# Where the buffers of a hybrid encoder layer start in their SBUF partition

## The chip, the cores and the metric

One core of one Trainium2 chip runs the whole layer in one launch. The metric is the device time of one execution in microseconds (us). TensorE is called PE for its matmuls and PEld for its weight loads, VectorE is DVE, ScalarE is ACT, GpSimd is POOL, and SyncE is SP.

## The reference

The layer works on x of 512 tokens by 1024 channels in float32. FFN 1 comes first, then a mixer in which attention and a gated recurrence (HGRN2) run side by side, then FFN 2 and a last norm:

```python
x = x + 0.5 * swiglu(rmsnorm(x, ffn1_norm_g), w_gate, w_up, w_down)      # 1024 -> 2816 -> 1024
h = rmsnorm(x, mix_norm_g)
aq, ak, av, hq, hff, hfb, hi, hg, ga, gb = split_columns(h @ w_in)
y_attn = axial_gqa_attention(aq, ak, av, ...) @ w_branch_attn
y_hgrn = hgrn2_bidirectional(hq, hff, hfb, hi, hg, ...) @ w_branch_hgrn
x = x + (sigmoid(ga) * y_attn + sigmoid(gb) * y_hgrn) @ w_out
x = x + 0.5 * swiglu(rmsnorm(x, ffn2_norm_g), w_gate, w_up, w_down)
return rmsnorm(x, final_norm_g)
```

## The kernel before

**Data.** All activations lie transposed, with 128 channels on the partitions and the 512 tokens along the partition, so that one tile of 512 float32 numbers is 2048 bytes long. Weights come from DRAM as a stream of units, in the fixed order up1, down1, proj, gates, branch, wout, up2, down2 (`STREAMS`, L50). One unit holds the weights of one output tile of 128 channels (for the down stages half of one).

**The split product.** A product of float32 precision is made from three matmuls in the type float32r. Weights and activations are each split into a high and a low part, and `product` (L972 to L982) issues, for each tile of 128 input channels, high times high (L978), high weights times low activations (L979) and low weights times high activations (L980). Each of them has 128x128 stationary weights and 512 moving columns, and so reads one moving tile of 2048 bytes from each partition. A unit of up, proj, gates and wout has 8 input tiles and so 24 such matmuls, a unit of down has 11 and so 33, and a unit of branch has 4 for each of its two banks and so 24.

**What each stage streams through PE.** The moving operands of up, proj and gates are `h_hi` and `h_lo`; of down `g_hi` and `g_lo`; of branch `ya_hi`, `ya_lo` and `yb`; of wout `m_hi` and `m_lo`. There are 44 units in each up stage, 16 in each down stage, 26 in proj, 16 in gates, 8 in branch and 8 in wout.

**How a unit is fed.** SP loads it into one of two slots of `raw` (L220) once DVE is done with that slot's last unit. ACT copies it rounded into `w_hi` (L356), DVE subtracts and writes `w_lo` (L640), three units ahead of PE. `w_hi` and `w_lo` have four slots each.

**The mixer.** While the proj units run, 16 attention items (scores L1057, transposes L1066, weighted values L1076) are put between them. Then come eight steps, one for each HGRN head, in which PE (L1157 to L1197), ACT, POOL and DVE pass the work to each other, with the 16 gate units spread between them. These matmuls are in plain float32, and each appears as two instructions in the trace. Their order on every engine is written out by hand.

**Where the arrays lie.** `sb` (L85) places arrays one behind the other in the partition, each at a multiple of 32 bytes; the first one starts at byte 16,512, which is 128 past a multiple of 256. `xT`, `h_hi`, `h_lo`, `raw`, `w_hi`, `w_lo`, `rs`, `sq_sum` and `sq` come first (L91 to L97). Each of them, each tile in them and each slot of `raw` and of the weights is a multiple of 256 bytes long, so all of these start 128 bytes past a multiple of 256; they are called the fixed buffers below. Then come `small` (ones and identity, L98) and some 16 arrays of 4 to 168 bytes (L100 to L111), and last the region of 96 KiB, which starts at byte 130,112, 64 bytes past a multiple of 256. Within it `at` (L119) places the stage buffers at multiples of 1 KiB, one stage's over another's: `g_hi`, `g_lo`, `ya_hi`, `ya_lo`, `yb`, `m_hi`, `m_lo` and nearly all of the mixer's tiles. So these all start 64 bytes past a multiple of 256.

Of the kernel before, what the change touches and what calls it, by code (L numbers as in the profile page):

```python
# [25 lines left out]
F32R = mybir.dt.float32r  # L26
# [6 lines left out]
P = 128  # L33
D, S, FF = 1024, 512, 2816
# [6 lines left out]
KT = D // P  # L41
# [3 lines left out]
DW = FT // 2 * P  # L45
RAW_SLOTS, W_SLOTS, AHEAD = 2, 4, 3
PAIRS = HH // 2


STREAMS = [("up1", 2 * FT, UW), ("down1", 2 * KT, DW), ("proj", 26, UW), ("gates", 2 * KT, UW),  # L50
# [30 lines left out]
def build(nc, xT_in, up1, down1, proj, gates, branch, wout, up2, down2, mix_const, small_const, gains, lb_logits, x_spill, outT):  # L81


    with ExitStack() as ctx:
        def sb(name, shape, dt=F32):  # L85
            return ctx.enter_context(nc.sbuf_tensor(name, shape, dt))
# [1 line left out]
        def sem(name):  # L88
            return ctx.enter_context(nc.semaphore(name))

        xT = sb("xT", [P, KT, S])  # L91
        h_hi, h_lo = sb("h_hi", [P, KT, S], F32R), sb("h_lo", [P, KT, S], F32R)
        raw = sb("raw", [P, RAW_SLOTS, DW])
        w_hi, w_lo = sb("w_hi", [P, W_SLOTS, DW], F32R), sb("w_lo", [P, W_SLOTS, DW], F32R)
        rs = sb("rs", [P, S])
        sq_sum = sb("sq_sum", [P, S])
        sq = sb("sq", [P, S])  # L97
        small = sb("small", [P, 2 * P])  # L98
        ones, ident = small[:, 0:P], small[:, P:2 * P]
        norm_v, norm_y, norm_t = (sb(n, [P, ST]) for n in ("norm_v", "norm_y", "norm_t"))  # L100
# [10 lines left out]
        b_last = sb("b_last", [P, NCH + 2])  # L111


        REGION = 96 * 1024
        region_at = -(-nc.sbuf_base // 32) * 32
        sb("region", [P, REGION // 4 + 8])
        ffn_words = 2 * FT * S

        def at(name, kib, shape, dt=F32):  # L119
            n = 4 * int(np.prod(shape[1:]))  # L120
            assert kib * 1024 + n <= REGION, name
            return nc.alloc_sbuf_tensor_at(name, shape, dt, offset=region_at + int(kib * 1024))
# [5 lines left out]
        forget = at("forget", 0, [P, HH, S])  # L128
        yb = at("yb", 0, [P, 2 * PAIRS, S], F32R)
        ya_hi, ya_lo = at("ya_hi", 16, [P, 4, S], F32R), at("ya_lo", 24, [P, 4, S], F32R)  # L130
# [207 lines left out]
        def _(act):  # L338
# [9 lines left out]
            def split_hi(cst, it=0, width=None):  # L348

                if isinstance(it, int):  # L350
                    if cst + 4 * it > last:
                        return
                    width = WIDTH[cst + 4 * it]
                act.wait_ge(raw_loaded[cst % 2], 16 * (cst // 2 + 1) + 32 * it)
                act.wait_ge(unit_done, cst + 1 + 4 * it)
                A(w_hi[:, cst % 4, 0:width], raw[:, cst % 2, 0:width], ACT.Copy).then_inc(hi_done, 1)  # L356
# [171 lines left out]
            def norm_exp(t):  # L528

                act.wait_ge(oms_done, t + 1)  # L530
                A(o_ms[:], ps[:, 6, :], ACT.Copy, bias=EPS).then_inc(oeps_done, 1)
                act.wait_ge(oeps_done, t + 1)
                A(o_rs[:], o_ms[:], ACT.Ln).then_inc(act_seq, 1)
                act.wait_ge(act_seq, 5 + t + 1)
                A(o_rs[:], o_rs[:], ACT.Exp, scale=-0.5).then_inc(or_done, 1)

            def yb_hi(t):
                act.wait_ge(on_done, t + 1)
                A(yb[:, 2 * t, :], o_u[:], ACT.Copy).then_inc(ybhi_done, 1)
# [45 lines left out]
            split_hi(gate_base + GATES_LAST[0] + AHEAD)  # L585
            norm_exp(PAIRS - 1)
            yb_hi(PAIRS - 1)
            split_hi(gate_base + GATES_LAST[1] + AHEAD)
# [28 lines left out]
        def _(dve):  # L617
# [199 lines left out]
            def gate_evac(g):  # L817

                if g == 0:
                    dve.wait_ge(spilled, 16)  # L820
                dve.wait_ge(unit_done, gate_base + g + 1 + W_CREDIT)
                tt(gate_at[g], ps[:, g % 2, :], rs[:], ALU.mult).then_inc(proj_read, 1)
# [23 lines left out]
            def normalize(t):  # L846

                dve.wait_ge(or_done, t + 1)
                link(newton(o_rs[:], o_ms[:], o_u[:]))
                link(stt(o_t[:], o_t[:], gain[:, 34 + t:35 + t], o_rs[:], ALU.mult, ALU.mult))  # L850
                tt(o_u[:], o_t[:], hgate[:, t, :], ALU.mult).then_inc(on_done, 1)
                dve.wait_ge(on_done, t + 1)

            def yb_lo(t):
                dve.wait_ge(ybhi_done, t + 1)
                tt(yb[:, 2 * t + 1, :], o_u[:], yb[:, 2 * t, :].bitcast(F32), ALU.subtract).then_inc(yblo_done, 1)
                dve.wait_ge(yblo_done, t + 1)
# [72 lines left out]
            gate_evac(g0)  # L930
            normalize(PAIRS - 1)
            yb_lo(PAIRS - 1)
            gate_evac(g1)
# [35 lines left out]
        def _(pe):  # L969
# [160 lines left out]
            def gate_unit(g):  # L1130
                cst = BASE["gates"] + g
                pe.wait_ge(lo_done, cst + 1 + RAW_CREDIT)
                pe.wait_ge(proj_read, len(PROJ) + g + 1)
                h_unit(g % 2, cst).then_inc(unit_done, 1)
# [10 lines left out]
            def mean_square(t):  # L1145
                pe.wait_ge(osq_done, t + 1)
                pe.wait_ge(kn_done, min(2 * t + 3, HH))
                T.matmul(ps[:, 6, :], c["head_mean"], o_ms[:], start=True, stop=True).then_inc(oms_done, 1)
# [65 lines left out]
            gate_unit(GATES_LAST[0])  # L1214
            mean_square(PAIRS - 1)
            gate_unit(GATES_LAST[1])
# [116 lines left out]
```

## Time and profile before

| | |
|---|---|
| median of 3 runs | 1279.48 us (1275.96 to 1281.13) |
| profiled execution | span 1278.4 us, from its first to its last instruction |
| its own time beside the span | not listed apart from the span |
| PE busy | 1227.4 us (96%) in 5792 matmuls |
| PEld, DVE, ACT, POOL busy | 1003.9, 685.6, 423.3, 121.4 us |
| DMA | 109.79 MB, mean 86 GB/s |

A busy PE only says that some matmul was on its way: matmuls overlap, and the trace gives each of the large ones about 390 ns although they follow each other more closely. What tells how fast PE works is the distance from the start of one to the start of the next, and this is how it is read below: from the first and the last start in a stretch and the number between them.

### The profile page before, as it was taken

To read this page: it belongs to the slowest core of one execution; us is meant where nothing else is said; L and a number is where in the kernel's file an instruction comes from. 1 tells how busy PE (TensorE), PEld (TensorE's weight loads), DVE (VectorE), ACT (ScalarE), POOL (GpSimd) and SP (SyncE) were. 2 spreads that over 40 slices of the span, in tenths; PEclk is the share of its full clock that TensorE was granted. 3 is DMA by queue.
4 is the path that set the end of the run, shared out by engine and by line. 5 is a ranking of instruction groups with operands and counts; after the bars stand their busy time and mean duration, and the time that the engine had idled before them with its cause. 6 is when DMAs were issued, how large, how long until landed. Compare 5 with 4: busy or idle time off the path is not lost.

```text
span 1278.4 us, 15682 instructions
## 1 busy us (share of the span) xinstructions
PE 1227.4 (96%) x5792; PEld 1003.9 (79%) x5792; DVE 685.6 (54%) x855; ACT 423.3 (33%) x585; POOL 121.4 (9%) x93
## 2 busy tenths in 40 slices
PE   6999999999999999999887899999999999999995
PEld 5788888888887778778786878788888888888883
DVE  4755555533326744544988776665655555542213
ACT  4322222322223332335543532543322222222220
POOL 3000000001001200000533330002000000000011
PEclk9999999999999999999969689999999999999997
DMA  4322222322223211111210102242322222342201
GB/s 170 115 98 98 98 98 98 122 99 91 84 103 130 96 50 67 50 51 50 66 34 17 34 17 80 85 165 84 98 97 88 96 97 98 105 135 91 90 23 66
DMA packets 28841, 109.79 MB, mean 86 GB/s; under 512 B 3456, under 2 KB 3584, under 8 KB 28416
## 3 DMA queue, kind: packets, MB, share of 16 engines
q1 hardware_dynamic: 26784, 101.72, 23.9%
q10 hardware_dynamic: 2016, 7.50, 1.6%
q8 instruction: 28, 0.46, 0.1%
q14 instruction: 13, 0.11, 0.0%
HBM read 105.02 MB, written 4.19 MB: 85 GB/s over the span
## 4 chain that ended last, share of the span: by engine, by line
PE 92%; DVE 5%; issue 1%; ACT 1%; ACTq 0%; DMA 0%; DVEq 0%; SPq 0%
PE ps L978 27%; PE ps L979 27%; PE ps L980 27%; PE ps L1076 2%; PE ps L1194 2%; PE ps L1197 2%; PE ps L1057 1%; PE ps L1066 1%; DVE state L912 1%; PE ps L1178 1%; DVE w_lo L628 0%; DVE xT L628 0%; DVE b_cum L628 0%; PE ps L1007 0%; PE ps L1128 0%
## 5 line engine op out<-in xcount | busy, mean ns | idle before, releaser
L978 PE MATMUL ps<-h_hi,w_hi 128*128 128x512 f32 x1040 | 416.3, 400 | 13.1 <-DVE w_lo L628 9.8
L979 PE MATMUL ps<-h_lo,w_hi 128*128 128x512 f32 x1040 | 408.0, 392 | 0.0
L980 PE MATMUL ps<-h_hi,w_lo 128*128 128x512 f32 x1040 | 407.4, 392 | 0.0
L628 DVE TENSOR_TENSOR w_lo<-raw,w_hi 128x1024 fp32r<-128x1024 f32 (+1 forms) x178 | 233.9, 1315 | 150.8 <-ACT w_hi L356 150.3
L978 PEld LDWEIGHTS ps<-h_hi,w_hi 128*128 128x128 f32 x1040 | 197.1, 189 | 69.2 <-issue 14.0
L356 ACT ACTIVATE w_hi<-raw 128x1024 fp32r<-128x1024 f32 (+1 forms) x178 | 197.2, 1110 | 124.9 <-PE ps L980 122.6
L980 PEld LDWEIGHTS ps<-h_hi,w_lo 128*128 128x128 f32 x1040 | 197.0, 189 | 42.3
L979 PEld LDWEIGHTS ps<-h_lo,w_hi 128*128 128x128 f32 x1040 | 197.4, 190 | 41.7 <-issue 1.9
L980 PE MATMUL ps<-g_hi,w_lo 128*128 128x512 f32 x352 | 138.7, 394 | 0.0
L978 PE MATMUL ps<-g_hi,w_hi 128*128 128x512 f32 x352 | 138.7, 394 | 0.0
L979 PE MATMUL ps<-g_lo,w_hi 128*128 128x512 f32 x352 | 138.7, 394 | 0.0
L384 ACT ACTIVATE g_hi<-un 128x512 f32 (+1 forms) x44 | 27.9, 635 | 249.5 <-DVE un L628 249.5
L628 DVE TENSOR_TENSOR un<-ps,rs 128x512 f32<-128x512 f32 x44 | 30.4, 691 | 119.8 <-PE ps L980 119.8
L980 PEld LDWEIGHTS ps<-g_hi,w_lo 128*128 128x128 f32 x352 | 65.8, 187 | 16.3
L978 PEld LDWEIGHTS ps<-g_hi,w_hi 128*128 128x128 f32 x352 | 65.8, 187 | 16.3
L979 PEld LDWEIGHTS ps<-g_lo,w_hi 128*128 128x128 f32 x352 | 65.8, 187 | 16.3
L631 DVE SCALAR_TENSOR_TENSOR xT<-ps,xT 128x512 f32 (+1 forms) x24 | 16.6, 692 | 100.9 <-PE ps L980 100.9
L364 ACT ACTIVATE sq<-xT 128x512 f32 (+1 forms) x24 | 15.2, 633 | 155.7 <-DVE xT L631 155.7
L240 POOL COPY sq_sum<-sq 128x512 f32<-128x512 f32 x3 | 1.8, 611 | 594.6 <-ACT sq L364 594.6
L628 DVE TENSOR_TENSOR g_lo<-un,g_hi 128x512 f32 (+1 forms) x44 | 30.5, 692 | 39.3 <-ACT g_hi L384 39.3
L1194 PE MATMUL ps<-sc_m,v_h 128*64 128x128 f32 x128 | 30.4, 382 | 18.3 <-DVE state L912 18.3
L243 POOL TENSOR_TENSOR sq_sum<-sq_sum,sq 128x512 f32<-128x512 f32 x20 | 25.9, 1294 | 214.8 <-ACT sq L364 214.8
(219 smaller groups left out, 1230.1 us busy)
## 6 DMA issues: line engine op xcount, KB each, us to landing
raw<-up_dram SPq DMA_DIRECT2D x88, 512.0 KB, 3.3
raw<-down_dram SPq DMA_DIRECT2D x32, 704.0 KB, 4.0
raw<-proj_dram SPq DMA_DIRECT2D x26, 512.0 KB, 3.2
raw<-gates_dram SPq DMA_DIRECT2D x16, 512.0 KB, 3.2
raw<-branch_dram SPq DMA_DIRECT2D x8, 512.0 KB, 3.3
raw<-wout_dram SPq DMA_DIRECT2D x8, 512.0 KB, 3.3
xT<-xT_dram ACTq DMA_DIRECT2D x8, 256.0 KB, 7.0
x_spill_dram<-xT ACTq DMA_DIRECT2D x1, 2048.0 KB, 7.5
```

The source lines that it names most:

```text
L243: nc.gpsimd.tensor_tensor(sq_sum[:], sq_sum[:], sq[:], ALU.add).then_inc(sum_done, 1)
L356: A(w_hi[:, cst % 4, 0:width], raw[:, cst % 2, 0:width], ACT.Copy).then_inc(hi_done, 1)
L364: A(sq[:], xT[:, n, :], ACT.Square).then_inc(sq_done, 1)
L384: A(g_hi[:, 2 * it + q, :], un[:], ACT.Copy).then_inc(ghi_done, 1)
L628: return V.tensor_tensor(out, a, b, op)
L631: return V.scalar_tensor_tensor(out, a, s, b, op0, op1)
L978: T.matmul(ps[:, bank, :], w_hi[:, slot, cols], moving_hi(j), start=start and j == 0, stop=False)
L979: T.matmul(ps[:, bank, :], w_hi[:, slot, cols], moving_lo(j), start=False, stop=False)
L980: ins = T.matmul(ps[:, bank, :], w_lo[:, slot, cols], moving_hi(j), start=False, stop=stop and j == tiles - 1)
L1076: ins = T.matmul(ps[:, 6, HD * a:HD * (a + 1)], prob_t[:, a, j, :], v_a[:, j, HD * a:HD * (a + 1)], start=j == 0, stop=j == ST - 1)
L1194: T.matmul(ps[rows, 7, cols], v_t, sc_m[:, d, cols], start=d == 0, stop=False)
L1197: ins = T.matmul(ps[rows, 7, cc], state[:, :, n], b_cum[h % 3][:, cc], start=False, stop=n == 4 * j + 3)
```

## The change

The small arrays are placed first. Behind them an array `to_line`, which nothing reads or writes, fills the partition up to byte 18,688, a multiple of 256. The large buffers follow in their old order and then the region, at byte 130,304. `small` starts at byte 16,512 now, and so it still lies 128 bytes past a multiple of 256. No instruction is added, removed or moved.

```diff
+LINE = 256
...
-        xT = sb("xT", [P, KT, S])
-        h_hi, h_lo = sb("h_hi", [P, KT, S], F32R), sb("h_lo", [P, KT, S], F32R)
-        raw = sb("raw", [P, RAW_SLOTS, DW])
-        w_hi, w_lo = sb("w_hi", [P, W_SLOTS, DW], F32R), sb("w_lo", [P, W_SLOTS, DW], F32R)
-        rs = sb("rs", [P, S])
-        sq_sum = sb("sq_sum", [P, S])
-        sq = sb("sq", [P, S])
         small = sb("small", [P, 2 * P])
...
+        pad_at = -(-nc.sbuf_base // 32) * 32
+        big_at = -(-(pad_at + 32) // LINE) * LINE
+        sb("to_line", [P, (big_at - pad_at) // 4])
+        xT = sb("xT", [P, KT, S])
+        h_hi, h_lo = sb("h_hi", [P, KT, S], F32R), sb("h_lo", [P, KT, S], F32R)
+        raw = sb("raw", [P, RAW_SLOTS, DW])
+        w_hi, w_lo = sb("w_hi", [P, W_SLOTS, DW], F32R), sb("w_lo", [P, W_SLOTS, DW], F32R)
+        rs = sb("rs", [P, S])
+        sq_sum = sb("sq_sum", [P, S])
+        sq = sb("sq", [P, S])
...
         REGION = 96 * 1024
-        region_at = -(-nc.sbuf_base // 32) * 32
-        sb("region", [P, REGION // 4 + 8])
+        region_at = nc.sbuf_base
+        sb("region", [P, REGION // 4])
+        assert big_at % LINE == 0 and region_at % LINE == 0
```

## Rows read from the trace of the kernel before

**Rows 1.** The page: busy time of each engine, and the chain by engine

```profile
PE 1227.4 (96%) x5792; PEld 1003.9 (79%) x5792; DVE 685.6 (54%) x855; ACT 423.3 (33%) x585; POOL 121.4 (9%) x93
...
PE 92%; DVE 5%; issue 1%; ACT 1%; ACTq 0%; DMA 0%; DVEq 0%; SPq 0%
```

**Rows 2.** Chain's shares by line: 38 to 268, 384 to 605, 914 to 1254 us

```profile
by line: PE ps L980 33.4%; PE ps L978 33.3%; PE ps L979 33.3%
...
by line: PE ps L978 23.1%; PE ps L980 21.6%; PE ps L979 21.5%; PE ps L1076 11.8%; PE ps L1057 7.7%; PE ps L1066 6.4%; PE ps L1128 2.0%; PE ps L1122 1.9%; PE ps L1115 1.1%; PE ps L1087 0.7%; PE ps L1007 0.4%; DVE rs L663 0.3%; DVE v_tmp L628
...
by line: PE ps L978 33.4%; PE ps L980 33.4%; PE ps L979 33.3%
```

**Rows 3.** Line L978 in up1, down2, wout, branch: count, durations, first and last start

```profile
L978 PE MATMUL ps<-h_hi,w_hi x294: 389/389/389, 44.2 to 243.5; 128*128 128x512 f32 x147
...
L978 PE MATMUL ps<-g_hi,w_hi x158: 394/394/394, 1144.0 to 1253.9; 128*128 128x512 f32 x158
...
L978 PE MATMUL ps<-m_hi,w_hi x43: 394/394/394, 860.1 to 889.5; 128*128 128x512 f32 x43
...
L978 PE MATMUL ps<-yb,w_hi x28: 394/394/394, 807.6 to 843.3; 128*128 128x512 f32 x28
L978 PE MATMUL ps<-ya_hi,w_hi x27: 394/394/394, 806.9 to 844.7; 128*128 128x512 f32 x27
```

**Rows 4.** Windows, PE: stretch, length, busy (count), granted clock, DMA share, GB/s

```profile
647.30:649.00 1.70, 1.70 (x4) 0.50 0.00 0
44.00:244.00 200.00, 200.00 (x884) 1.00 0.32 105
1144.00:1254.00 110.00, 110.00 (x473) 1.00 0.21 69
```

**Rows 5.** Timeline, PE, from 647.8 us: start, duration, instruction

```profile
647.80 0.63 PE L979 MATMUL ps<-h_lo,w_hi 128*128 128x512 f32 x1
648.23 0.63 PE L980 MATMUL ps<-h_hi,w_lo 128*128 128x512 f32 x1
648.66 0.62 PE L978 MATMUL ps<-h_hi,w_hi 128*128 128x512 f32 x1
649.09 0.43 PE L979 MATMUL ps<-h_lo,w_hi 128*128 128x512 f32 x1
```

**Rows 6.** The chain in order of time: start, length, plain float32 matmuls

```profile
390.24 0.87 PE ps L1007 x2
...
398.81 0.86 PE ps L1122 x2
```

**Rows 7.** Groups by line and form, DVE and ACT: busy, mean ns, idle before

```profile
L628 DVE TENSOR_TENSOR un<-un,gn 128x512 f32<-128x512 f32 x44 | 30.4, 692 | 1.5
...
L631 DVE SCALAR_TENSOR_TENSOR xT<-ps,xT 128x512 f32 x20 | 13.8, 692 | 65.5 <-PE ps L980 65.5
...
L384 ACT ACTIVATE g_hi<-un 128x512 f32 x40 | 25.4, 635 | 226.9 <-DVE un L628 226.9
...
L364 ACT ACTIVATE sq<-xT 128x512 f32 x20 | 12.7, 633 | 114.6 <-DVE xT L631 114.6
```

**Rows 8.** Line L978, weight loads in up2: durations min/median/max, first and last start

```profile
L978 PEld LDWEIGHTS ps<-h_hi,w_hi x294: 187/188/188, 914.4 to 1113.6; 128*128 128x128 f32 x147
```

**Rows 9.** Windows, all engines, up1: stretch, length, PE, PEld, DVE, ACT, POOL

```profile
37.60:268.00 230.40, 230.40 (x1016) 190.42 (x1015) 129.76 (x153) 71.35 (x88) 0.00 (x0) 1.00 0.31 104
```

**Rows 10.** Waits and DMA issues: a unit's rounding; median us to landing

```profile
ACT w_hi L356 <- PE ps L980: 122.6, 56, 4.8
...
raw<-up_dram SPq DMA_DIRECT2D x88, 512.0 KB, 3.3
```

**Rows 11.** The chain at the gate stage's start: the transfer on it

```profile
617.08 3.44 DMA raw<-gates_dram
```

**Rows 12.** Stretch 640 to 800: chain by line; groups by line (mean ns)

```profile
by line: PE ps L1194 14.4%; PE ps L1197 14.1%; PE ps L978 12.9%; PE ps L979 11.4%; PE ps L980 11.2%; issue 8.7%; DVE state L912 8.6%; PE ps L1178 6.0%; PE ps L1148 2.1%; DVE b_cum L628 1.9%; DVE o_u L628 1.1%; DVE o_rs L631 1.1%; DVE o_t L6
...
L978 PE MATMUL ps<-h_hi,w_hi 128*128 128x512 f32 x82 | 36.3, 443 | 0.0
```

## The prediction

> **What bounds the kernel now.** I read the busy times and the chain first. PE is busy for 96% of the span and 92% of the chain that ended last is PE's [rows 1]. Then the chain by stretch: from 38 to 268 us (up1) and from 914 to 1254 us (up2 and most of down2) it holds nothing but the three lines of the split product, a third each, and from 384 to 605 us (proj with attention) these three still make 66% and PE's other lines nearly all of the rest [rows 2]. So in these stretches the time is the number of matmuls times the distance from one to the next, and the third view is that distance.
>
> Line L978 is every third matmul of a unit. In up1 it starts 294 times from 44.2 to 243.5 us: 199.3 / 293 / 3 = 226.7 ns for each matmul. In down2 it starts 158 times from 1144.0 to 1253.9 us: 109.9 / 157 / 3 = 233.3 ns. In wout it is 29.4 / 42 / 3 = 233.3 ns, and in branch, where the two banks have 55 such starts from 806.9 to 844.7 us, 37.8 / 54 / 3 = 233.3 ns [rows 3]. The shape is the same in all of them and so is the granted clock, 1.00 [rows 4], which is 2.4 GHz. One column a clock would be 512 / 2.4 = 213.3 ns, so 13.4 ns are lost on each matmul of up and 20.0 ns on each of down, wout and branch. What divides the two kinds is where the moving tile starts: `h_hi` and `h_lo` are fixed buffers, 128 bytes past a multiple of 256, and all the others lie in the region, 64 bytes past one. The weights are the same fixed buffers in both.
>
> At the other clock nothing is lost. After a gate unit's start at 647 us the granted clock is 0.50 [rows 4], that is 1.2 GHz, and the three distances from 647.80 to 649.09 us are 430 ns on average, where 512 / 1.2 is 426.7 [rows 5]. Here the moving tile is a fixed buffer too. A cost that each instruction pays would show here as well. A limit on how fast the tile is read, which PE only meets at its full rate, would not.
>
> **The reading that I take.** The loss has a size that fits the addresses. A tile of 2048 bytes that starts 128 bytes past a multiple of 256 ends 128 bytes before the next one, and one that starts 64 past it ends 192 before it. If a read went on to the end of the last block of 256 bytes that it touches, it would take as long as 2048 + 128 = 2176 bytes or 2048 + 192 = 2240 bytes. At 4 bytes a clock that is 544 or 560 clocks, which at 2.4 GHz is 226.7 or 233.3 ns: both measured distances, with nothing fitted. A tile that starts on a multiple of 256 ends on one, and nothing is left over: 213.3 ns. This is an inference from two offsets, and offset 0 isn't in the trace.
>
> **The change part by part.** It moves addresses and nothing else: no instruction, wait, transfer or place in a queue (SP's and POOL's among them) changes, and `to_line` is never touched.
>
> *Moving tiles at offset 0.* The distance becomes 213.3 ns and what an instruction costs by itself. Plain float32 matmuls of 512 columns bound that cost: the chain gives two of them 0.87 us (moving operand in a fixed buffer) and 0.86 us (in the region) [rows 6], so 430 to 435 ns each. If these take two clocks a column (426.7 ns), 3 to 8 ns are over, rounding included, for a matmul of twice the length. I bound it by 0 and 6 ns and take 2, nearer to the half-clock rows, where about 3 are over with a rounding of as much. So I take 215.3 ns, with ends at 213.3 and 219.3. This saves 11.4 ns (7.4 to 13.4) on a matmul whose moving tile was in a fixed buffer and 18.0 ns (14.0 to 20.0) on one from the region.
>
> The Trainium skill, in "TensorE: Matmul & The Clock Gate", section "Back-to-back issue gap", gives N / 2.4 + 2.5 ns, or 215.8 ns for 512 columns; no stretch of this trace shows that distance, its nearest being 226.7. By that figure the sum below would be 57.0 us.
>
> *The sum, over matmuls on the path.* Up: 2 x 44 units x 24 = 2112, some 10 of them at half clock, so 2100 x 11.4 = 23.9 us. Down: 2 x 16 x 33 = 1056 x 18.0 = 19.0 us. Branch and wout: 16 units x 24 = 384 x 18.0 = 6.9 us. Proj: 26 x 24 = 624 x 11.4 = 7.1 us, all of it counted, because PE has the chain there. Gates: from 640 to 800 us the split product is 35.5% of the chain, 57 us, and L978 starts 82 times with a mean duration of 443 ns where 389 is a full-clock matmul's and about 630 a half-clock one's [rows 3, 5, 12]. So about 54 / 241 = 22% of 246 matmuls run at half clock and gain nothing, and 192 x 11.4 = 2.2 us is saved. Heads 0 to 7 wait for DVE's scan right behind this work, but the scan itself waits for PE, so I count it in full. The earlier gate units lie beside DVE's work and count as nothing. Together: 59.1 us. Against the profiled span this gives 1278.4 - 59.1 = 1219.3; the median stands 1.1 us above that span, and gives 1220.4, so 1220.
>
> With 213.3 ns the same terms are 28.1, 21.1, 7.7, 8.4 and 2.6: 67.9 us, or 1212. With 219.3 ns they are 15.5, 14.8, 5.4, 4.6 and 1.4: 41.7 us, or 1238.
>
> *What could stop PE from going faster.* A unit of up would take 24 x 215.3 ns = 5.2 us. DVE works 129.8 of 230.4 us there and ACT 71.4 [rows 9]; at 5% less time both stay under 60% busy. ACT waits for PE before rounding a unit, 56 times [rows 10], so it is ahead of it, and a unit lands 3.3 us after its issue [rows 10] while two slots give it more than 5. A weight load takes 188 ns [rows 8], under every distance above, if only by 25 ns at 213.3.
>
> *DVE, ACT, POOL.* A 128x512 product on region tiles takes DVE 692 ns, and one on PSUM and a fixed buffer 692; ACT takes 635 and 633 ns [rows 7]. At 64 and 128 the address does nothing, so I cost it at 0, bounded by the 2 ns between these rows either way. POOL is off the chain [rows 1] and its cover is PE's work; were that cover gone, its 121 us would count, but no row makes it wait for another address.
>
> *Plain float32 matmuls.* 0.86 and 0.87 us for the two offsets [rows 6]: 0, with 5 ns a matmul either way as the bound. Of 5792 matmuls [rows 1] 4560 are the product's; of the other 1232 I put half on the path: 3 us.
>
> *DMA.* Raw's rows in SBUF start elsewhere too. One transfer of 3.44 us is on the chain, where 3.3 is usual [rows 10, 11]: 0, bounded by 0.2 us either way.
>
> **The rivals.**
>
> *The block is 128 bytes (B).* Then an offset of 128 is already aligned, the 13.4 ns of the up stages are something else, and only the region's tiles gain, the 6.7 ns between 233.3 and 226.7 [rows 3]: (1056 + 384) x 6.67 = 9.6 us, so 1270. For it: only a difference of 6.7 ns is shown to go with the address. Against it: 13.4 ns must then be a constant that vanishes at half clock and happens to equal 32 columns.
>
> *Slower (C).* The two distances also fit a cost of the first, partial block: 192 bytes at offset 64 and 128 bytes at offset 128, streamed once more before the rest flows. Its place is the start of each tile's read, and a tile on the multiple would have a whole first block of 256 bytes: 576 clocks, 240.0 ns. That is +13.3 ns on up, proj and gates (2100 + 624 + 192) and +6.7 ns on 1440 others: 38.9 + 9.6 = 48.5 us, so 1328. It decides when the distance at offset 0 is over 226.7 ns. Against it: the engine would restart at every tile even where the data lie best, and such a cost is harder to hide at half clock.
>
> *No change (D).* The difference belongs to the stages, or to 64-byte lines, and all the starts are alike: 1279.5. Against it, four stages of different loads fall into two sharp values by the buffer's place. The Trainium skill, in "SBUF — State Buffer", section "Specifications (TRN2)", gives lines of 16 bytes; by that all starts before and after are on a line, and the time would stay at 1279.5. The trace's two distances speak against 16 bytes being the whole story.
>
> That the change doesn't do what it says is ruled out by its sizes: every buffer behind `to_line` is a multiple of 256 long, and the region's start is asserted.
>
> **How the numbers follow.** The reading above: 0.75; B 0.11; C 0.06; D 0.08. The likeliest case's own range is 1208 to 1241, its two ends with 3 us for the smaller bounds; I give it 0.71 of its 0.75. To reach 8 in 10 the range takes in B with 2 us of margin and a little below: 1207 to 1272. About 0.5% is what a measurement of this kernel can tell from no change, 6 us. Faster: 0.75 and nearly all of B, 0.85; the same: D and the rest of B, 0.09; slower: C, 0.06.
>
> **What would show it right or wrong.** Right: L978's starts 646 ns apart in up and in down alike, so that the two kinds no longer differ; the half-clock distances still 427 ns; the same counts everywhere; PE's share of the chain still above 90%. B: 680 ns in both. C: 720 ns in both. D: 680 and 700 as before. If the distances shrink but the span doesn't, the weights' feed is late: the wait of PE for `w_lo` would appear in the up stages, where there is none now. If gates or heads eat their part, the loss is under 3 us.

## The result and the profile after

The changed kernel takes 1268.65 us (median of 6, 1266.24 to 1270.64) against 1279.77 us before (median of 6): the ratio is 0.992, with a 95% interval of 0.990 to 0.994. So it is faster by 0.8%, 11 us, where 59 were forecast. Its profiled execution has a span of 1268.4 us, 10.0 less than before, and took 1270.24 us.

The page of the changed kernel, busy time of each engine and the chain by engine, beside [rows 1]:

```profile
PE 1216.4 (96%) x5792; PEld 1004.1 (79%) x5792; DVE 685.8 (54%) x855; ACT 422.6 (33%) x585; POOL 122.0 (10%) x93
...
PE 91%; DVE 5%; issue 1%; ACT 1%; ACTq 0%; DMA 0%; DVEq 0%; SPq 0%
```

The counts are the same and so is the picture; PE is busy for 11 us less. Where the time came from is seen in the distances, as in [rows 3]. The first matmul of each triple is line L985 now. The view of that line in up1, up2, down2, wout and branch (count, durations in ns, first and last start in us) reads:

```profile
L985 PE MATMUL ps<-h_hi,w_hi x295: 389/389/389, 43.6 to 243.5; 128*128 128x512 f32 x148
...
L985 PE MATMUL ps<-h_hi,w_hi x295: 389/389/389, 913.8 to 1113.7; 128*128 128x512 f32 x148
...
L985 PE MATMUL ps<-g_hi,w_hi x163: 389/389/389, 1134.8 to 1244.9; 128*128 128x512 f32 x163
...
L985 PE MATMUL ps<-m_hi,w_hi x45: 389/389/389, 854.8 to 884.7; 128*128 128x512 f32 x45
...
L985 PE MATMUL ps<-yb,w_hi x26: 389/389/389, 805.1 to 838.5; 128*128 128x512 f32 x26
L985 PE MATMUL ps<-ya_hi,w_hi x26: 389/389/389, 806.5 to 839.8; 128*128 128x512 f32 x26
```

Up is unchanged: 199.9 / 294 / 3 = 226.6 ns. Down is 110.1 / 162 / 3 = 226.5 ns where it was 233.3, wout 29.9 / 44 / 3 = 226.5, and branch (52 starts from 805.1 to 839.8 us) 34.7 / 51 / 3 = 226.8. The stages that streamed from the region have come down to up's distance, and up has not moved. 1440 matmuls by 6.67 ns are 9.6 us, and the span fell by 10.0, so this is the whole gain.

The groups by line and form of DVE and ACT (busy us, mean ns, idle before), beside [rows 7], and the chain's plain float32 pairs and transfer, beside [rows 6, 11]:

```profile
L635 DVE TENSOR_TENSOR un<-un,gn 128x512 f32<-128x512 f32 x44 | 30.5, 692 | 1.5
...
L391 ACT ACTIVATE g_hi<-un 128x512 f32 x40 | 25.3, 632 | 226.9 <-DVE un L635 226.9
...
L638 DVE SCALAR_TENSOR_TENSOR xT<-ps,xT 128x512 f32 x20 | 13.8, 692 | 61.6 <-PE ps L987 61.6
...
L371 ACT ACTIVATE sq<-xT 128x512 f32 x20 | 12.7, 633 | 110.7 <-DVE xT L638 110.7
```

```profile
386.79 0.88 PE ps L1014 x2
395.32 0.86 PE ps L1129 x2
...
613.12 3.42 DMA raw<-gates_dram
```

None of these operations has moved by more than 3 ns, and neither the plain float32 pairs nor the transfer by more than 20.

### The profile page after: what moved, and what is told of

It reads as the page before. It is cut to its first block, busy times and chain, and to the rows that moved or that the text cites. A ratio compares the mean times of both kernels' runs of the same rounds, so it can differ in the third digit from the quotient of the medians.

```text
span 1268.4 us, 15682 instructions
## 1 busy us (share of the span) xinstructions
PE 1216.4 (96%) x5792; PEld 1004.1 (79%) x5792; DVE 685.8 (54%) x855; ACT 422.6 (33%) x585; POOL 122.0 (10%) x93
## 4 chain that ended last, share of the span: by engine, by line
PE 91%; DVE 5%; issue 1%; ACT 1%; ACTq 0%; DMA 0%; DVEq 0%; SPq 0%
PE ps L985 27%; PE ps L987 27%; PE ps L986 27%; PE ps L1083 2%; PE ps L1204 2%; PE ps L1201 2%; PE ps L1064 1%; PE ps L1073 1%; DVE state L919 1%; PE ps L1185 1%; DVE w_lo L635 1%; DVE xT L635 1%; DVE b_cum L635 0%; PE ps L1014 0%; PE ps L1129 0%
## 5 line engine op out<-in xcount | busy, mean ns | idle before, releaser
L985 PE MATMUL ps<-h_hi,w_hi 128*128 128x512 f32 x1040 | 416.2, 400 | 13.1 <-DVE w_lo L635 9.9
L986 PE MATMUL ps<-h_lo,w_hi 128*128 128x512 f32 x1040 | 408.0, 392 | 0.0
L987 PE MATMUL ps<-h_hi,w_lo 128*128 128x512 f32 x1040 | 407.8, 392 | 0.0
L985 PEld LDWEIGHTS ps<-h_hi,w_hi 128*128 128x128 f32 x1040 | 197.5, 190 | 68.6 <-issue 13.8
L987 PEld LDWEIGHTS ps<-h_hi,w_lo 128*128 128x128 f32 x1040 | 197.1, 189 | 42.4
L986 PEld LDWEIGHTS ps<-h_lo,w_hi 128*128 128x128 f32 x1040 | 197.5, 190 | 41.9 <-issue 1.9
L985 PE MATMUL ps<-g_hi,w_hi 128*128 128x512 f32 x352 | 136.9, 389 | 0.0
L986 PE MATMUL ps<-g_lo,w_hi 128*128 128x512 f32 x352 | 136.9, 389 | 0.0
L987 PE MATMUL ps<-g_hi,w_lo 128*128 128x512 f32 x352 | 136.9, 389 | 0.0
L986 PEld LDWEIGHTS ps<-g_lo,w_hi 128*128 128x128 f32 x352 | 66.1, 188 | 13.8
L985 PEld LDWEIGHTS ps<-g_hi,w_hi 128*128 128x128 f32 x352 | 66.1, 188 | 13.7
L987 PEld LDWEIGHTS ps<-g_hi,w_lo 128*128 128x128 f32 x352 | 66.1, 188 | 13.6
```

The lines of the kernel that those rows point to most:

```text
L985: T.matmul(ps[:, bank, :], w_hi[:, slot, cols], moving_hi(j), start=start and j == 0, stop=False)
L986: T.matmul(ps[:, bank, :], w_hi[:, slot, cols], moving_lo(j), start=False, stop=False)
L987: ins = T.matmul(ps[:, bank, :], w_lo[:, slot, cols], moving_hi(j), start=False, stop=stop and j == tiles - 1)
```

## The experiments

In all of them the distance is worked out as above, from the first and the last start of a line in a stretch. "Places" are byte offsets past a multiple of 256 in the partition. Where no number of runs is given the time is that of a single run, and the argument rests on the distances in its trace. "..." marks lines of an edit that are left out.

**The region alone.** The kernel before, in its old order, with only the region moved by 64 bytes, to 128.

```diff
-        region_at = -(-nc.sbuf_base // 32) * 32
+        region_at = -(-nc.sbuf_base // 128) * 128
...
```

> The kernel before, with only the region moved by 64 bytes, so that it too starts 128 bytes past a multiple of 256. Theory 1 (a moving tile has to start on a multiple of 128 bytes; the 13.3 ns that remain on every split-product matmul have another cause): 226.7 ns from one matmul to the next in every stage, 680 ns between starts of L978 in down, branch and wout as in up, and 1440 x 6.67 ns = 9.6 us saved, so about 1269 us, the same as the changed kernel. Theory of 256-byte blocks (the changed kernel's gain needs offset 0): down, branch and wout would not reach 226.7 ns, or the time would stay above the changed kernel's by some us.

It took 1269.27 us (median of 5), ratio 0.992 (0.991 to 0.994): the changed kernel's time. The down stage, line L979 here:

```profile
L979 PE MATMUL ps<-g_hi,w_hi x148: 389/389/389, 1140.0 to 1240.0; 128*128 128x512 f32 x148
```

That is 100.0 / 147 / 3 = 226.8 ns. The shift of the region carries the whole gain; reordering the small arrays and moving the fixed buffers from 128 to 0 gave nothing. A multiple of 256 is not needed.

**The weights alone.** `w_hi` and `w_lo` at 64, all moving tiles at 0.

```diff
+        sb("off64", [P, 16])
         w_hi, w_lo = sb("w_hi", [P, W_SLOTS, DW], F32R), sb("w_lo", [P, W_SLOTS, DW], F32R)
+        sb("on256", [P, 48])
```

> The changed kernel with w_hi and w_lo alone moved to 64 bytes past a multiple of 256, all moving tiles still on a multiple. Theory 1 (only the moving tile's start counts): 226.7 ns everywhere, about 1269 us. Rival (what counts is where moving tile and weights lie to each other: equal offsets in up before and everywhere after, unequal ones in down, branch and wout before): 233.3 ns in all stages, 4356 matmuls on the path x 6.67 = 29 us more, about 1298 us. A third, that weights off the 128-byte grid load more slowly: the weight load's 188 ns would grow.

It took 1296.83 us. Line L987 in up1 and in down2, weight loads (PEld) and matmuls:

```profile
L987 PEld LDWEIGHTS ps<-h_hi,w_hi x286: 188/188/188, 44.0 to 243.5; 128*128 128x128 f32 x143
L987 PE MATMUL ps<-h_hi,w_hi x286: 393/396/398, 44.3 to 243.8; 128*128 128x512 f32 x143
...
L987 PE MATMUL ps<-g_hi,w_hi x150: 393/396/398, 1160.1 to 1264.4; 128*128 128x512 f32 x150
```

199.5 / 285 / 3 = 233.3 ns in up, 104.3 / 149 / 3 = 233.3 in down. The moving tiles all lie at 0, and still every stage has the slow distance. So the moving tile's own place was never the point: before the change `h_hi` lay at 128 as `w_hi` did, and the region at 64. The load itself takes 188 ns as ever [rows 8].

**Other places of the moving tiles.** `h_hi` at 16 and `h_lo` at 132 (the expectation counts from multiples of 128 and so has 4); `g_hi`, `ya_hi` and `yb` at 32; `g_lo`, `ya_lo` and both `m` at 96. The weights stay at 0.

```diff
-        h_hi, h_lo = sb("h_hi", [P, KT, S], F32R), sb("h_lo", [P, KT, S], F32R)
+        h_space = [sb(n, [P, KT * S + 32], F32R) for n in ("h_hi", "h_lo")]
+        h_hi, h_lo = (t[:, w:w + KT * S].rearrange("p (a b) -> p a b", b=S) for t, w in zip(h_space, (4, 1)))
...
+            off = 32 if kib < 24 else 96
-            return nc.alloc_sbuf_tensor_at(name, shape, dt, offset=region_at + int(kib * 1024))
+            return nc.alloc_sbuf_tensor_at(name, shape, dt, offset=region_at + int(kib * 1024) + off)
```

> The changed kernel with moving tiles at other offsets past a multiple of 128: h_hi 16, h_lo 4, g_hi, ya_hi and yb 32, g_lo, ya_lo, m_hi and m_lo 96 bytes. Theory 1 in its form 'the read runs on to the end of the last block of 128 bytes' gives (128 - offset) / 4 columns more than the 544 clocks at offset 0: 238.3 ns after a matmul that streams h_hi, 239.6 after h_lo, 236.7 after g_hi, 230.0 after g_lo and m; about 1314 us. Rival (aligned to 128 or not, two values only): 233.3 ns everywhere, 1268.7 + 4356 x 6.67 ns = 1298 us. Rival (steps of 64 bytes, of which offset 64 was the middle one): 240.0 ns for 4, 16 and 32, 233.3 for 96.

It took 1289.89 us, and none of the three forecasts is met. The timeline of PE in wout (both moving parts at 96) and in up1 (16 and 132), start and duration in us:

```profile
870.09 0.39 PE L987 MATMUL ps<-m_hi,w_hi 128*128 128x512 f32 x1
870.32 0.40 PE L988 MATMUL ps<-m_lo,w_hi 128*128 128x512 f32 x1
870.56 0.39 PE L989 MATMUL ps<-m_hi,w_lo 128*128 128x512 f32 x1
870.79 0.39 PE L987 MATMUL ps<-m_hi,w_hi 128*128 128x512 f32 x1
```

```profile
99.68 0.39 PE L987 MATMUL ps<-h_hi,w_hi 128*128 128x512 f32 x1
99.91 0.40 PE L988 MATMUL ps<-h_lo,w_hi 128*128 128x512 f32 x1
100.15 0.39 PE L989 MATMUL ps<-h_hi,w_lo 128*128 128x512 f32 x1
100.38 0.39 PE L987 MATMUL ps<-h_hi,w_hi 128*128 128x512 f32 x1
```

A triple at 96 takes 0.70 us by these rows, and over wout, where L987 starts 64 times from 855.4 to 899.5 us, it is 44.1 / 63 / 3 = 233.3 ns a matmul, which is what 64 took before the change. A read that ran on to the end of its block of 256 or of 128 bytes would have given 230.0 either way. So the loss does not grow and shrink with the offset as the forecast's formula has it. In up1, with places that differ within a triple, the three distances are 230, 240 and 230 ns by these rows; over the stretch, with 289 starts of L987 from 44.2 to 243.9 us, the mean is 199.7 / 288 / 3 = 231.1 ns.

**Two matmuls of 256 columns.** For the 13.3 ns that are left even where all lie alike.

```diff
...
+                    halves = (slice(0, S // 2), slice(S // 2, S))
+                    for n, half in enumerate(halves):
+                        T.matmul(ps[:, bank, half], w_hi[:, slot, cols], moving_hi(j)[:, half], start=first and n == 0, stop=False)
...
```

> The changed kernel with each split-product matmul issued as two of 256 columns with the same weights, for the 13.3 ns that remain over 512 columns at 2.4 GHz. If they are paid once by each instruction: 106.7 + 13.3 = 120.0 ns for each half, 240 for both, 13.3 ns x some 4290 = 57 us more, about 1326 us. If they go with the bytes read (17 clocks for 16 columns): 113.3 ns for each half and the time stays at about 1269 us. If the weight loads bound it, the halves come at their rate, whatever that is: the plain float32 matmuls of this trace come 112 ns apart.

It took 1326.59 us. L988, two of six matmuls now, starts 556 times in up1:

```profile
L988 PE MATMUL ps<-h_hi,w_hi x556: 283/283/283, 44.3 to 243.9; 128*128 128x256 f32 x186
```

199.6 / 555 / 3 = 119.9 ns for 256 columns, which are 106.7 ns at one a clock. So each matmul, with its weight load, loses 13.2 ns with 256 columns as with 512. The forecast's third case, that the loads themselves set this pace, is not excluded by this run.

**All at 64 or 192.** Fixed buffers and weights at 64, the region at 192.

```diff
+        sb("off64", [P, 16])
         xT = sb("xT", [P, KT, S])
...
+        sb("off128", [P, 32])
         region_at = nc.sbuf_base
...
```

> The changed kernel with all fixed buffers, the weights too, 64 bytes past a multiple of 256, and the region 192 past it: nothing lies on a multiple of 128, but moving tiles and weights lie alike to it. Theory 2 (formed after the runs with other weight and tile offsets: the weight load for the next matmul takes turns with the moving tile's read, for 32 clocks of 2.4 GHz where both lie alike to 128 bytes and 48 where they don't): 226.7 ns in all stages, about 1269 us. Rival (each of the two has to be on the grid by itself): 233.3 ns or more everywhere, 1298 us or above. Rival (alike to 256 bytes): 226.7 ns in up, 233.3 in down, branch and wout, 1279 us.

It took 1275.79 us. Line L987 in up1 and down2:

```profile
L987 PE MATMUL ps<-h_hi,w_hi x295: 389/389/389, 44.0 to 243.9; 128*128 128x512 f32 x148
...
L987 PE MATMUL ps<-g_hi,w_hi x143: 392/398/398, 1145.0 to 1244.4; 128*128 128x512 f32 x143
```

Up has 226.6 ns with nothing on a multiple of 128: being alike is enough. Down has 99.4 / 142 / 3 = 233.3 ns, with 128 bytes between moving tiles and weights. So the distance from moving tile to weights counts, and 128 is not alike: this is the third forecast. It rules out the 128-byte block of rival B too.

**The weights 256 bytes further.**

```diff
+        sb("off256", [P, 64])
         w_hi, w_lo = sb("w_hi", [P, W_SLOTS, DW], F32R), sb("w_lo", [P, W_SLOTS, DW], F32R)
+        sb("on512", [P, 64])
```

> The changed kernel with w_hi and w_lo moved by 256 bytes against all moving tiles. Theory 3 (what counts is whether moving tiles and weights lie alike to a grid; 64, 128 and 192 bytes apart have been seen to cost 6.7 ns more, and 32 and 96 too): with a grid of 256 bytes 226.7 ns everywhere and about 1269 us; with a grid of 512 bytes 233.3 ns everywhere and about 1297 us, as with the weights 64 bytes off.

It took 1269.23 us. Line L987 in up1 and down2:

```profile
L987 PE MATMUL ps<-h_hi,w_hi x294: 389/389/389, 44.1 to 243.4; 128*128 128x512 f32 x147
...
L987 PE MATMUL ps<-g_hi,w_hi x148: 389/389/389, 1139.7 to 1239.7; 128*128 128x512 f32 x148
```

That is 226.7 ns in up and 226.8 in down. The grid is one of 256 bytes.

**One of the two weight parts off.** `w_lo` at 64, `w_hi` at 0.

```diff
-        w_hi, w_lo = sb("w_hi", [P, W_SLOTS, DW], F32R), sb("w_lo", [P, W_SLOTS, DW], F32R)
+        w_hi = sb("w_hi", [P, W_SLOTS, DW], F32R)
+        sb("off64", [P, 16])
+        w_lo = sb("w_lo", [P, W_SLOTS, DW], F32R)
+        sb("on256", [P, 48])
```

> The changed kernel with w_lo alone 64 bytes off and w_hi where it was: which matmul is slowed, the one that streams while w_lo is being loaded (the one over the low activations, whose successor uses w_lo), or the one that multiplies by w_lo? Theory 3 in the form 'the stream meets the load of the next weights': only one of three matmuls is slowed, that over the low activations, 233.3 ns against 226.7, some 9.7 us more, about 1278 us. Rival 'the stream meets its own weights': the third matmul is slowed, the same total. Rival 'any disturbance spoils the rhythm of the whole sequence': over 690 ns for three, above 1283 us.

It took 1289.62 us. The timeline of PE in up1:

```profile
99.98 0.40 PE L990 MATMUL ps<-h_hi,w_lo 128*128 128x512 f32 x1
100.22 0.39 PE L988 MATMUL ps<-h_hi,w_hi 128*128 128x512 f32 x1
100.45 0.39 PE L989 MATMUL ps<-h_lo,w_hi 128*128 128x512 f32 x1
100.68 0.40 PE L990 MATMUL ps<-h_hi,w_lo 128*128 128x512 f32 x1
100.91 0.39 PE L988 MATMUL ps<-h_hi,w_hi 128*128 128x512 f32 x1
```

L988 starts 289 times from 44.1 to 243.7 us, 693 ns for three, which is twice 6.7 ns over 680 and not once. By these rows the distance from the matmul by `w_lo` (L990) to the next is 240 and then 230 ns, and the others are 230, so the loss is spread and not one matmul's alone. The forecast of a disturbed rhythm (over 690 ns, above 1283 us) is met and the other two are not; which stream meets which load stays open.

**Two more places.** `h_hi` and `h_lo` at 240, the region at 224.

```diff
+        h_space = sb("h_space", [P, 2 * KT * S + 64], F32R)
+        h_hi, h_lo = (h_space[:, w:w + KT * S].rearrange("p (a b) -> p a b", b=S) for w in (60, 60 + KT * S))
...
-            return nc.alloc_sbuf_tensor_at(name, shape, dt, offset=region_at + int(kib * 1024))
+            return nc.alloc_sbuf_tensor_at(name, shape, dt, offset=region_at + int(kib * 1024) + 224)
```

> The changed kernel with h_hi and h_lo 240 bytes and all region tiles 224 bytes past a multiple of 256, weights on the multiple. Theory 3 without more detail (alike or not): 233.3 ns everywhere, about 1297 us. If there is a better place than 0, one in which stream and load meet less, one of the two comes below 226.7 ns. With offsets of 16 and 4 the three matmuls of a triple took 226, 238 and 229 ns, so 231 is another possible outcome for 240.

It took 1305.98 us: 200.3 / 282 / 3 = 236.8 ns in up1 at 240 (283 starts of L986 from 43.6 to 243.9 us) and 99.4 / 142 / 3 = 233.3 ns in down2 at 224 (143 starts from 1169.9 to 1269.3 us). No place that was tried is better than alike, and 16 bytes short of it is the worst.

**Fewer weight columns.** 64, then 32 of the 128; the other output channels are left out.

```diff
...
-                    cols = slice(P * (off + j), P * (off + j + 1))
+                    cols = slice(P * (off + j), P * (off + j) + HD)
-                    T.matmul(ps[:, bank, :], w_hi[:, slot, cols], moving_hi(j), start=start and j == 0, stop=False)
+                    T.matmul(ps[0:HD, bank, :], w_hi[:, slot, cols], moving_hi(j), start=start and j == 0, stop=False)
...
```

> The changed kernel with 64 of the 128 weight columns of each split-product matmul; half of the output channels are left out and stay zero. Theory 2 (a clock for every 16 bytes of weights): 16 clocks in place of 32, 528 clocks or 220.0 ns from one matmul to the next, some 4290 x 6.67 ns = 29 us less than the changed kernel, about 1240 us. Rival (13.3 ns of each matmul, whatever it loads): 226.7 ns and about 1269 us.

> The changed kernel with 32 of the 128 weight columns of each split-product matmul; three quarters of the output channels are left out and stay zero. Theory 2: 8 clocks, 520 in all, 216.7 ns, some 4290 x 10 ns = 43 us less than the changed kernel, about 1226 us; if a matmul also costs a few ns by itself, these show here first. Rival (13.3 ns whatever it loads): 226.7 ns, 1269 us.

They took 1276.46 and 1288.38 us, both longer than the changed kernel, against both forecasts. Line L988 in up1, first with 64, then with 32 columns:

```profile
L988 PE MATMUL ps<-h_hi,w_hi x290: 387/390/393, 43.9 to 243.3; 128*64 128x512 f32 x145
L988 PEld LDWEIGHTS ps<-h_hi,w_hi x290: 134/134/134, 44.4 to 243.8; 128*64 128x64 f32 x145
```

```profile
L988 PE MATMUL ps<-h_hi,w_hi x289: 391/392/397, 43.6 to 243.8; 128*32 128x512 f32 x145
L988 PEld LDWEIGHTS ps<-h_hi,w_hi x288: 107/108/112, 44.1 to 243.6; 128*32 128x32 f32 x144
```

The loads shorten from 188 to 134 and 108 ns, and the distances grow to 199.4 / 289 / 3 = 230.0 and 200.2 / 288 / 3 = 231.7 ns. A clock for every 16 bytes of weights, the price that the expectations call theory 2, falls. Here the longest load goes with the shortest distance.

**Two-byte parts.** The split into bfloat16 in place of float32r, with the changed places and with the old ones. Each number keeps fewer bits.

```diff
-F32R = mybir.dt.float32r
+F32R = mybir.dt.bfloat16
...
-                tt(w_lo[:, cst % 4, 0:width], raw[:, cst % 2, 0:width], w_hi[:, cst % 4, 0:width].bitcast(F32),
+                tt(w_lo[:, cst % 4, 0:width], raw[:, cst % 2, 0:width], w_hi[:, cst % 4, 0:width],
...
```

> The changed kernel with the high and low parts of the split product in bfloat16 in place of float32r, so that weights and moving tiles have half the bytes and the product keeps fewer bits. Theory 2 (moving reads and weight reads share what SBUF gives PE): a moving column of 2 bytes leaves room for the loads, and the matmuls come 213 to 216 ns apart, some 4290 x 11 to 13 ns less, 1213 to 1222 us. Rival (a cost of each matmul or weight switch): 226.7 ns, about 1269 us. Rival (half the weight bytes at a clock for 16 bytes, nothing else): 220.0 ns, about 1240 us.

> The kernel before, with its old places (fixed buffers 128, region 64 past a multiple of 256), and the parts of the split product in bfloat16. If at 2 bytes a column the address no longer matters: 215.8 ns in all stages and 1217 us, as with the changed kernel's places. If it still matters: down, branch and wout above 215.8 ns by up to 6.7, at most 9.6 us more, 1227 us.

They took 1216.82 us, ratio 0.952 (0.949 to 0.954), and 1216.80 us, ratio 0.952 (0.948 to 0.957), medians of 4. Line L985 in up1 and down2 with the changed places:

```profile
L985 PE MATMUL ps<-h_hi,w_hi x294: 379/379/379, 43.9 to 233.6; 128*128 128x512 bf16 x147
L985 PEld LDWEIGHTS ps<-h_hi,w_hi x293: 97/98/98, 44.3 to 233.4; 128*128 128x128 bf16 x147
...
L985 PE MATMUL ps<-g_hi,w_hi x139: 379/379/379, 1100.1 to 1189.5; 128*128 128x512 bf16 x139
```

and with the old ones (L979):

```profile
L979 PE MATMUL ps<-h_hi,w_hi x294: 379/379/379, 43.7 to 233.4; 128*128 128x512 bf16 x147
...
L979 PE MATMUL ps<-g_hi,w_hi x140: 379/379/379, 1099.9 to 1189.9; 128*128 128x512 bf16 x140
```

That is 215.8 and 215.9 ns, and 215.8 and 215.8 ns: with two-byte operands 2.5 ns over one column a clock are left, and no effect of the place. The run changes the stream and the load together (98 ns a load for 188), so it doesn't tell which of the two matters. This is the version that beats both kernels, by 52 us against the changed one, if its precision will do.

**The load read from one place, the stream read from one place.** In the first, each weight tile is its first column 128 times; in the second, up2 alone streams the first token's column 512 times. The rest of these products is left out.

```diff
+                    w0 = P * (off + j)
+                    one_hi, one_lo = (w[:, slot, w0:w0 + 1].to_broadcast([P, P]) for w in (w_hi, w_lo))
-                    T.matmul(ps[:, bank, :], w_hi[:, slot, cols], moving_hi(j), start=start and j == 0, stop=False)
+                    T.matmul(ps[:, bank, :], one_hi, moving_hi(j), start=start and j == 0, stop=False)
...
```

```diff
+            def one_unit(bank, cst, wait=None):
+                one = lambda t: t.to_broadcast([P, S])
+                return product(bank, cst % 4, KT, lambda j: one(h_hi[:, j, 0:1]), lambda j: one(h_lo[:, j, 0:1]), wait)
...
```

> The changed kernel with each weight tile of the split product replaced by its first column, read 128 times; the other weights are left out. The load still puts 128x128 float32r weights into PE, but it reads 4 bytes of a partition in place of 512, at one place. If the 13.3 ns that remain when all lie alike come from the stream meeting the load's reads in SBUF: below 226.7 ns, down to the 213 to 216 of the two-byte type, some 4290 x 11 ns = 47 us less than the changed kernel, about 1222 us, and no difference between places. If they are a cost of loading float32r weights or of switching them: 226.7 ns, about 1269 us. If reads of one place meet the stream more often: above 226.7 ns.

> The changed kernel in which the up units of FFN 2 stream the first token's column 512 times over in place of 512 tokens; the other tokens' products are left out there, and all other stages are unchanged. The weights are loaded as before, the stream's read stays at one place. If the remaining 13.3 ns come from the stream and the load meeting in SBUF: up2 below 226.7 ns, 213 to 216, some 1056 x 11 ns = 12 us less, about 1257 us. If they are PE's own for 4-byte operands: 226.7 ns in up2 as in up1, about 1269 us.

The first took 1288.17 us: L987 starts 289 times from 43.8 to 244.0 us in up1, 231.7 ns, which is its forecast's third case. The second took 1257.44 us; line L985 in its up1 and its up2:

```profile
L985 PE MATMUL ps<-h_hi,w_hi x294: 389/389/389, 44.1 to 243.3; 128*128 128x512 f32 x147
...
L985 PE MATMUL ps<-h_hi,w_hi x279: 379/379/379, 909.9 to 1089.9; 128*128 128x512 f32 x140
L985 PEld LDWEIGHTS ps<-h_hi,w_hi x278: 189/189/189, 910.4 to 1089.7; 128*128 128x128 f32 x139
```

Up1 has 199.2 / 293 / 3 = 226.6 ns, up2 has 180.0 / 278 / 3 = 215.8. Same type, same columns, same weight loads of 189 ns, all 1056 matmuls: when the stream stays in one place, 10.8 ns of the 13.3 are gone. So PE can take 512 four-byte columns in 215.8 ns, and the 10.8 ns go with the stream's walk through SBUF. That the load beside it has a part in them is not shown: no run streams float32r columns without a load. Letting the load stay in one place does not help.

## Why the prediction was wrong

**What held.** The bound: the chain is PE's, and each ns a matmul shows in the total. The counts by stage, the measured distances, the terms for the matmuls from the region as far as they came: 1440 x 6.67 = 9.6 us against 10.0 in the span. DVE, ACT, DMA and the plain float32 matmuls at 0. The half-clock distance: from 664.31 to 665.59 us in the changed kernel three take 1.28 us, 426.7 ns each, as in [rows 5]. And the margin of the feed, since PE runs at 215.8 ns in the up and down stages of the two-byte kernel.

**The step that failed** is "The reading that I take", that the loss is the rest of the last 256-byte block that a moving tile touches, and with it the first term, "Moving tiles at offset 0. The distance becomes 213.3 ns and what an instruction costs by itself". At offset 0 the distance is 226.6 ns. Two measured values, 226.7 and 233.3, had been explained by two offsets with nothing fitted, but the weights lay at 128 in both cases, and that the offset was also the one *between* the two operands was not considered. The argument before it, that a cost of each instruction would show at half clock too, led the same way: at full clock a matmul of 256 columns loses as many ns as one of 512, and still nothing is lost at half clock. Of the sum, up (23.9 us), proj (7.1) and gates (2.2) came to nothing (the split product of proj and gates starts from 378.2 to 804.5 us before and from 374.8 to 800.8 after, 426.3 and 426.0 us); down came to 7.0 of 19.0 and branch with wout to 2.6 of 6.9.

**What the runs put in its place.** Two things were taken for one. The 6.7 ns between the two kinds come from where moving tile and weights lie to each other: alike to 256 bytes gives 226.7 ns (at 0, at 128, at 64, and 256 apart). Moving tiles that lie 32, 96, 128, 192 or 224 bytes past the weights, counted to 256, take 233.3 ns or, where the places differ within a triple, close to it, and 236.8 at 240. The kernel before and the run with the weights at 64 are both the case of 192, that is 64 short of the weights; 64 past them was not run. The other 10.8 ns down to 215.8 go when both operands have two bytes or when the stream stays in one place, and no place in SBUF that was tried takes them away. Only the first part was in reach of this change, and it needed 64 bytes for the region and no more.

Being alike is not the whole condition. In the changed kernel the first distances are long again where the split product starts anew after other matmuls, or goes on after a rise of the clock. The timeline of PE in a gate unit, at a granted clock of 1.00:

```profile
666.43 0.39 PE L985 MATMUL ps<-h_hi,w_hi 128*128 128x512 f32 x1
...
667.82 0.39 PE L985 MATMUL ps<-h_hi,w_hi 128*128 128x512 f32 x1
...
668.51 0.39 PE L985 MATMUL ps<-h_hi,w_hi 128*128 128x512 f32 x1
...
669.87 0.39 PE L985 MATMUL ps<-h_hi,w_hi 128*128 128x512 f32 x1
```

The first six distances are 1.39 / 6 = 231.7 ns and the last six 1.36 / 6 = 226.7, with the same buffers. In proj, behind attention's matmuls, five distances from 471.86 to 473.02 us are 232.0 ns, and eight from 473.25 to 475.06 us 226.3. So the loss depends on more than the places. That it is the moment at which the two reads meet is a guess, and no run here tests it.

**The rivals.** The measured time lies in the stated range only because this was stretched to take in B; the likeliest case's own ended at 1241. B's time, 1270, is the measured one within 1.4 us, and its terms are the right ones, but its mechanism isn't, so that its hit is in part luck: with the weights at 64, a tile at 0 is slow, and with a difference of 128 it is slow too. Its argument, that only the 6.7 ns are shown to go with the address, was the sound one, and it had deserved more than 0.11. D is excluded by the interval of the ratio, C by the distances.

**The two rules.** The distance of 215.8 ns that the Trainium skill gives in "TensorE: Matmul & The Clock Gate", section "Back-to-back issue gap", for the isolated matmul is what the two-byte kernel and the one-column stream show (215.8). The changed kernel, with 226.7, does not. The same page of the Trainium skill says, in "Step-by-step: what each phase is for", that loading the next weights takes no SBUF bandwidth from the running matmul. The runs disagree for four-byte operands at full clock: moving the weights alone, with moving tiles and instructions untouched, cost 6.7 ns on each matmul of up1 and down2.

**What stays open.** How the two reads share SBUF: why the price is the same 16 clocks in so many places, why a shorter load costs more, why the first distances of a sequence are long, and whether a wait falls on the stream or on the load. The trace has only starts and ends of whole instructions.

## What to carry to other kernels

Compare the distance from matmul to matmul with one column a clock before explaining it, and when an offset seems to explain a loss, list the offsets of all operands that are read at that time: a moving tile that is slow may only lie wrongly to its weights. With float32r operands at full clock, place moving tiles and weights alike to 256 bytes (6.7 ns on each matmul of 512 columns here), and don't expect more from alignment. Where the precision allows it, two-byte parts bring the distance to 215.8 ns, 17.5 ns less than the slow stages had before, and make the two sets of places equal.

## What was not expected of the hardware

- A full-clock float32r matmul of 512 columns takes 226.7 ns with moving tile and weights alike, 231.7 to 232.0 at the start of a sequence, and 215.8 ns if its stream reads one place; at half clock it takes 426.7 ns and nothing is lost.
- Moving only the weights by 64 bytes costs 6.7 ns a matmul; by 256 bytes it costs nothing.
- Loading 64 or 32 weight columns in place of 128 shortens the load (134 and 108 ns for 188) and lengthens the distance (230.0 and 231.7 ns).
- Halving the columns of a matmul leaves its loss as it is: 119.9 ns for 256 columns, 13.2 over one a clock, as for 512.
